# Delta rule: masks ahead of scaling, finer waits, input read back by quarters, the next program's first weight slot multiplied in its tail

**Profile.** The page is one execution under the profiler, slowest core; times in us unless marked ns, Lnnn a source line. Parts: engine busy times, 40 slices in busy tenths (PEclk is TensorE's granted clock), DMA queues, the critical chain, the costliest instruction groups (busy, mean ns, idle before and its releaser), DMA issues. The chain is left out here.

```text
span 2674.5 us, 37409 instructions
## 1 busy us (share of the span) xinstructions
PE 2513.5 (94%) x15022; PEld 2147.2 (80%) x15022; DVE 1428.7 (53%) x2011; ACT 751.7 (28%) x1205; POOL 1295.4 (48%) x417
## 2 busy tenths in 40 slices
PE   7999999998998999998999998988889999959997
PEld 5888888887897888786888876878878898948775
DVE  5687787378664652035111216365453153459997
ACT  5101000134202422024100114334431011137874
POOL 1455465432642067774777775552336776610000
PEclk9999999999999999998999998998899999979998
DMA  7233443224211022231223234210022322539994
GB/s 276 101 139 134 163 144 118 100 69 169 79 63 35 20 95 95 94 130 64 94 86 110 85 104 163 79 64 2 2 80 95 127 95 80 214 138 396 372 372 169
DMA packets 57030, 335.47 MB, mean 125 GB/s; under 512 B 7124, under 2 KB 8276, under 8 KB 27648
## 3 DMA queue, kind: packets, MB, share of 16 engines
q1 hardware_dynamic: 55312, 327.84, 33.6%
q0 software_dynamic: 1584, 5.78, 0.5%
HBM read 315.23 MB, written 22.07 MB: 126 GB/s over the span
## 5 line engine op out<-in xcount | busy, mean ns | idle before, releaser
L189 POOL TENSOR_TENSOR whi<-raw,one_col 128x2048 fp32r<-128x2048 f32 (+4 forms) x155 | 519.4, 3351 | 805.9 <-PE bank L209 662.6
L192 POOL TENSOR_TENSOR wlo<-raw,whi 128x2048 fp32r<-128x2048 f32 (+4 forms) x155 | 682.8, 4405 | 12.2
L358 DVE SCALAR_TENSOR_TENSOR cond_junk<-cond_ring,cond_rows 128x1024 f32<-128x1024 f32 x112 | 237.6, 2121 | 15.8 <-DMA cond_ring<-w_ada_rows_dram 7.7
L207 PE MATMUL bank<-uh_a,whi 128*128 128x512 f32 (+1 forms) x704 | 237.7, 338 | 2.6 <-DVE ul_a L554 1.4
L208 PE MATMUL bank<-ul_a,whi 128*128 128x512 f32 (+1 forms) x704 | 237.4, 337 | 0.0
L209 PE MATMUL bank<-uh_a,wlo 128*128 128x512 f32 (+1 forms) x704 | 236.9, 337 | 0.0
L4000 DVE TENSOR_TENSOR moe_wl<-moe_raw,moe_wh 128x2048 fp32r<-128x2048 f32 x84 | 189.5, 2284 | 7.2 <-DMA xs_scratch<-moe_tok,moe_dest 5.4
L3936 ACT ACTIVATE moe_wh<-moe_raw 128x2048 fp32r<-128x2048 f32 x84 | 159.8, 1912 | 25.6 <-PE bank L3911 19.7
L207 PEld LDWEIGHTS bank<-uh_a,whi 128*128 128x128 f32 x704 | 134.0, 190 | 17.9 <-issue 3.6
L207 PE MATMUL bank<-uh_b,whi 128*128 128x512 f32 x352 | 138.9, 395 | 7.9 <-DVE ul_b L1073 6.9
L209 PEld LDWEIGHTS bank<-uh_a,wlo 128*128 128x128 f32 x704 | 133.9, 190 | 14.1
(11 more groups left out here) (641 smaller groups left out, 6413.4 us busy)
## 6 DMA issues: line engine op xcount, KB each, us to landing
moe_raw<-moe_w_dram SPq DMA_DIRECT2D x84, 1024.0 KB, 7.7
cond_ring<-w_ada_rows_dram SPq DMA_DIRECT2D x56, 512.0 KB, 3.6
raw<-gu_a_dram SPq DMA_DIRECT2D x22, 1024.0 KB, 6.0
raw<-gu_b_dram SPq DMA_DIRECT2D x22, 1024.0 KB, 4.8
raw<-wqkv_dram SPq DMA_DIRECT2D x12, 1024.0 KB, 4.8
raw<-dn_b_dram SPq DMA_DIRECT2D x16, 704.0 KB, 4.1
n_ada<-w_ada_dram SPq DMA_DIRECT2D x8, 1024.0 KB, 19.6
raw<-wv_dram SPq DMA_DIRECT2D x8, 1024.0 KB, 4.8
```

The lines of the kernel that those rows point to most:

```text
L189: e.nc.gpsimd.tensor_tensor(e.whi[p][:, 0:f], e.raw[p][:, 0:f], e.one_col[:, 0:1].to_broadcast([P, f]), ALU.mult).then_inc(e.w_hi, 1)
L192: e.nc.gpsimd.tensor_tensor(e.wlo[p][:, 0:f], e.raw[p][:, 0:f], e.whi[p][:, 0:f].bitcast(F32), ALU.subtract).then_inc(e.w_split, 1)
L207: e.nc.tensor.matmul(out, wh, xh, start=first, stop=False)
L358: V.scalar_tensor_tensor(self.junk[:, :], w[:, :], 1.0, self.rows[:, s, :], ALU.mult, ALU.mult, accum_out=e.mods[:, n0 + u, s:s + 1]).then ...
```

**Starting point.**

| what | us |
|---|---|
| median of 3 runs | 2676.83 (2673.25 to 2684.01) |
| the profiled execution | 2676.32, span 2674.5 |
| PE busy, whole span | 2513.5 (94%) |
| PE busy in 1820 to 1860, 1860 to 1900, 1900 to 1940, 1940 to 1980 | 36.10, 36.62, 34.86, 34.52 of 40 each |
| granted clock in these four | 0.86, 0.87, 0.91, 1.00 |
| GpSimd busy in these four | 14.52, 12.34, 14.43, 7.52 |
| PE idle in the tail (four gaps from 1963 to 1977) | 2.01, 0.69, 0.69 and 0.87 |

**Computes.**

```python
q, k, v = jnp.split(jax.nn.silu(causal_depthwise_conv(qkv, conv_w)), 3, axis=-1)
a_mat = jnp.where(strict, jnp.einsum("bnhtk,bnhsk->bnhts", k_beta, k) * decay, 0.0) + eye
u = solve(a_mat, v_beta)                                # triangular solves by chunk
w = solve(a_mat, k_beta * jnp.exp(g_cum)[..., None])
def step(state, inp):
    v_new = u_c - jnp.einsum("bhtk,bhkv->bhtv", w_c, state)
    out = jnp.einsum("bhtk,bhkv->bhtv", q_c, state) + jnp.einsum("bhts,bhsv->bhtv", qk_c, v_new)
    state = state * gl_c[..., None, None] + jnp.einsum("bhsk,bhsv->bhkv", k_c, v_new)
    return state, out
o = o * lax.rsqrt(jnp.mean(o * o, axis=-1, keepdims=True) + NORM_EPS) * dn_norm_g
o = o * jax.nn.silu(z)                                  # z = u @ w_z
y_dn = o @ w_dn_out
```

**Modification.** Four things. GpSimd makes the next chunk's masks of levels 1 and 2 ahead of the scaling of this chunk. Some waits of TensorE stand later and are for less: the broadcast matmuls of `prep` no longer wait for `n_ready` and `qk_ready`, the first half's `outputs` neither, and `first_turn` of the next chunk is issued inside level 6, ahead of `updates`. The read-back is in quarters, the high parts as soon as `prep` is over, each low part behind its chunk's `scaled`. In the tail TensorE also multiplies slot `b`, the first of `wz2`, in five pieces (16 products of three passes), with slot `b + 1` split by GpSimd in the same program; and the semaphores of this program are cleared by ScalarE instead of GpSimd.

```diff
@@ -96,13 +96,13 @@
         assert offset + size <= LIMIT, (self.name, name, offset + size - LIMIT)
         return self.nc.alloc_sbuf_tensor_at(f"{self.name}_{name}", shape, dt, offset=offset)
 
-    def close(self):
+    def close(self, eng=None):
 
         if self.e.block is not None:
             self.e.open_stages.append(self)
             return
         for s in self.used:
-            self.nc.gpsimd.sem_clear(s)
+            (eng or self.nc.gpsimd).sem_clear(s)
         for s in self.e.cleared:
             self.nc.release_semaphore(s)
         self.e.cleared = self.used
@@ -119,14 +119,14 @@
 
 
 @contextlib.contextmanager
-def one_block(e):
+def one_block(e, reset=None):
 
     with e.nc.Block() as block:
         e.block, e.open_stages = block, []
         yield
     e.block = None
     for stage in e.open_stages:
-        stage.close()
+        stage.close(reset)
 
 
 def slots(eng, a, b, body, straight=False):
@@ -1353,8 +1353,8 @@
 
 
     def __init__(self, seg, pe_body, act_body=None, dve_body=None, ready=None, act_start=None, dve_start=None,
-                 sp_start=None, sp_end=None, stages=(), straight=False, pe_end=None):
-        self.straight, self.pe_end = straight, pe_end
+                 sp_start=None, sp_end=None, stages=(), straight=False, pe_end=None, begun=0):
+        self.straight, self.pe_end, self.begun = straight, pe_end, begun
         self.seg, self.pe_body, self.act_body, self.dve_body, self.ready = seg, pe_body, act_body, dve_body, ready
         self.act_start, self.dve_start, self.sp_start, self.sp_end, self.stages = (
             act_start, dve_start, sp_start, sp_end, stages)
@@ -1381,6 +1381,7 @@
             r.pe_body(pe, p, i, ready).then_inc(e.slot_done, 1)
 
         a, b = START[r.seg]
+        a += r.begun
         if r.ready is not None:
             slots(pe, a, a + 1, lambda *s: body(*s, ready=lambda k: r.ready(pe, k)))
             a += 1
@@ -2391,6 +2392,24 @@
                    ready=ready, stages=(st,)), running.acc
 
 
+class ReadBack:
+
+    def __init__(self, e, xh, xl):
+        self.e, self.st, self.xh, self.xl = e, Stage(e, "back"), xh, xl
+        self.landed = [self.st.sem(f"in{k}") for k in range(4)]
+
+    def load_high(self, sp, k):
+        kk = slice(2 * k, 2 * k + 2)
+        sp.dma_start(self.xh[:, kk, :].bitcast(F32), self.e.dram["uh_s"][:, kk, :]).then_inc(self.landed[k], 16)
+
+    def load_low(self, sp, k):
+        kk = slice(2 * k, 2 * k + 2)
+        sp.dma_start(self.xl[:, kk, :].bitcast(F32), self.e.dram["ul_s"][:, kk, :]).then_inc(self.landed[k], 16)
+
+    def wait(self, eng, k):
+        eng.wait_ge(self.landed[k // 2], 32)
+
+
 class DeltaRows:
 
 
@@ -2486,7 +2505,7 @@
                                      self.e.bank[4][:, 0:NCH * 4 * DNH]).then_inc(self.col_ready, 1)
 
 
-def project_delta(e, xh, xl, QF, KF, KT_, VT, GR, RQ, CN, CK, front, rows, at, R, SEL, COL, GL, LMASK, DMASK, areas, reload):
+def project_delta(e, xh, xl, QF, KF, KT_, VT, GR, RQ, CN, CK, front, rows, at, R, SEL, COL, GL, LMASK, DMASK, areas, back):
 
 
 
@@ -2507,7 +2526,7 @@
     NQK = DNH
     conv_w = PARAM_AT["conv_w_2"]
     kept_before = lambda i: 2 * max(0, i - NQK // 2)
-    sp_span, pool_span = feed_ahead(e, b)
+    sp_span, pool_span = feed_ahead(e, b, 1)
 
     def target(i, n):
         m = 2 * i + n
@@ -2604,13 +2623,17 @@
             sp.dma_start(DMASK[:, :], e.dram["decay_mask"]).then_inc(s["mask_in"], 16)
             sp.dma_start(e.dram["uh_s"], xh[:, :, :].bitcast(F32)).then_inc(spilled, 16)
             sp.dma_start(e.dram["ul_s"], xl[:, :, :].bitcast(F32)).then_inc(spilled, 16)
-            feed_sp(e, sp, (sp_span[0] + 1, sp_span[1]))
+            feed_sp(e, sp, (sp_span[0] + 1, sp_span[1] - 1))
             sp.wait_ge(spilled, 32)
             sp.wait_ge(s["mask_in"], 32)
             wait(sp, "prep", ALL)
             wait(sp, "scores", 2)
-            wait(sp, "scaled", ALL)
-            reload(sp)
+            for k in range(4):
+                back.load_high(sp, k)
+            for k in range(4):
+                wait(sp, "scaled", 2 * k + 2)
+                back.load_low(sp, k)
+            feed_sp(e, sp, (sp_span[1] - 1, sp_span[1]))
 
         @block.gpsimd
         def _(pool):
@@ -2643,25 +2666,29 @@
             feed_pool(e, pool, (pool_span[0], b))
             wait(pool, "mask_in", 32)
             lowest(0, 0)
-            feed_pool(e, pool, (b, pool_span[1]))
+            feed_pool(e, pool, (b, b + 1))
             lowest(0, 1)
             for x in range(2):
                 level(0, 1, x)
             pool.wait_ge(e.slot_done, b)
             pool.wait_ge(kept, 2 * (NS - NQK // 2))
             pool.wait_ge(spilled, 32)
+            for x in range(2):
+                level(0, 2, x)
             for it in range(NCH):
-                for m in range(1, LEVELS):
+                for m in range(2, LEVELS):
                     if m + 1 < LAST:
                         for x in range(2):
                             level(it, m + 1, x)
                     if m in (3, 5) and it + 1 < NCH:
                         lowest(it + 1, m // 2 - 1)
+                if it + 1 < NCH:
+                    for m in (1, 2):
+                        for x in range(2):
+                            level(it + 1, m, x)
                 for x in range(2):
                     scale(it, x)
-                if it + 1 < NCH:
-                    for x in range(2):
-                        level(it + 1, 1, x)
+            feed_pool(e, pool, (b + 1, pool_span[1]))
 
         @block.tensor
         def _(pe):
@@ -2701,8 +2728,9 @@
                         pe.wait_ge(squared, 2 * NQK)
                     if c == 1:
                         wait(pe, "xt1", 2)
-                    wait(pe, "n_ready", 2 * c + x)
-                    wait(pe, "qk_ready", 2 * c + x)
+                    if c == 1 and x == 0:
+                        wait(pe, "n_ready", 2)
+                        wait(pe, "qk_ready", 2)
                     wait(pe, "dec", 2 * c + x)
                     if x == 0:
                         wait(pe, "s_ready", 2 * (c - 3) + 1)
@@ -2717,6 +2745,8 @@
             def prep_products(c, x):
                 kk, qk, _ = prep_banks(c, x)
                 cc = slice(c * P, (c + 1) * P)
+                wait(pe, "n_ready", 2 * c + x)
+                wait(pe, "qk_ready", 2 * c + x)
                 for n in range(4):
                     h = 4 * x + n
                     nc.tensor.matmul(head(kk, n), KF[:, h, cc], KF[:, h, cc], start=True, stop=True)
@@ -2825,9 +2855,8 @@
                 inter, intra, upd = out_banks[x]
                 cc = slice(c * P, (c + 1) * P)
                 wait(pe, "v_ready", 2 * c + 2)
-                wait(pe, "n_ready", min(2 * (c + 2) + 2, ALL))
-                wait(pe, "qk_ready", min(2 * (c + 2) + 2, ALL))
                 if x:
+                    wait(pe, "qk_ready", min(2 * (c + 2) + 2, ALL))
                     wait(pe, "i_ready", 2 * c + 1)
                     wait(pe, "o_ready", 2 * c + 1)
                 for n in range(4):
@@ -2836,10 +2865,27 @@
 
             def updates(c, x):
                 _, intra, upd = out_banks[x]
+                wait(pe, "n_ready", min(2 * (c + 2) + 2, ALL))
                 for n in range(4):
                     nc.tensor.matmul(head(intra, n), head(QK[c % 3][x], n), head(VN[x], n), start=True, stop=True)
                     last = nc.tensor.matmul(head(upd, n), head(KD[x], n), head(VN[x], n), start=True, stop=True)
                 last.then_inc(s["o_psum"], 1)
+
+            def next_product(lo, hi):
+
+                if lo == 0:
+                    pe_slot_begin(e, pe, b)
+                    wait(pe, "xt_ready", step(NCH - 1, LAST, 1) + 1)
+                p = b % 2
+                for j in range(lo, hi):
+                    k, n = j // 2, j % 2
+                    if j % 4 == 0:
+                        back.wait(pe, k)
+                    at = (n * KT + k) * P
+                    last = three_pass(e, e.bank[2 * p + n][:, :], e.whi[p][:, at:at + P], e.wlo[p][:, at:at + P],
+                                      back.xh[:, k, :], back.xl[:, k, :], k == 0, k == KT - 1)
+                if hi == 2 * KT:
+                    last.then_inc(e.slot_done, 1)
 
             for i in range(NS):
                 slots(pe, g0 + i, g0 + i + 1, fm(2, between=(lambda: early_scores(i - NS + 2)) if i >= NS - 2 else None,
@@ -2866,6 +2912,8 @@
                         prep(nxt, m // 2)
                     if d >= 0:
                         if m == 2:
+                            if it == NCH:
+                                next_product(0, 4)
                             keys(d, 0)
                         if m == 4:
                             values(d, 0)
@@ -2874,18 +2922,24 @@
                     if c < NCH:
                         for x in range(2):
                             right(c, m, x)
+                    if m == LAST and nxt < NCH:
```

(33 more changed lines are left out.)

**Forecast.** The prediction took TensorE to bound the kernel, busy 34.5 to 36.6 of every 40 us in the delta rule. It summed 6 us (chunk waits) and 6 us (hand-over) to 12 off 2676.8, so 2665 us, range 2656 to 2674.

**Effect.** The kernel now needs 1.2% less time.

The kernel after takes 2645.92 us (2641.24 to 2650.04, 4 runs) against 2678.39 us before (4 runs); the ratio is 0.9876, 95% interval 0.9857 to 0.9895. The profiled execution has a span of 2642.2 us, 32.3 less than before. TensorE's mean granted clock went from 0.969 to 0.974.

A forecast was written before the change was run, and what follows sets the result against it.

The forecast's parts named there:

- both terms of the sum: 6 us from TensorE's waits inside the chunks and 6 us from the hand-over, 12 us off 2676.8.
- The waits, counted as 8.5 us: In the chunks, TensorE's waits of 5.8 us for masks and 2.7 us for decayed products go; 6 us of them won.
- The discount for the levels' way through ScalarE and VectorE: In the chunks, only 6 of the 8.5 us counted, since each level still goes through ScalarE and VectorE.
- The clock, taken as a risk: A denser TensorE gets a lower clock, already 0.86 to 0.91 in three of four stretches, costing more than the masks bring.
- The hand-over, 5 to 7 us: Between programs, slot b moves into the tail and slot b + 1 starts earlier; a net 5 to 7 us off.
- The tail was to grow by 6 to 7 us: Slot b's 11 us fill the tail's gaps (4.3 us) and lengthen the tail by 6 to 7 us.
- where 8 were counted: At the hand-over, slot b + 1 starts at about 1989 instead of 1996.9, 8 us off.
- VectorE's chain ahead of the square root: At the hand-over, an 18 us chain, half of it slow operations beside GpSimd's splits, which may now be done by then.
- not at 2008 as the forecast had it: At the hand-over in the kernel before, slot b + 2, the third, was put as starting at 2008.
- a condition that the banks come early: At the hand-over, slot b + 2 needs slot b's banks, freed after the square root; expected at about 2001 to 2003.
- its strongest rival: VectorE's chain stays 18 us, banks come at 2009, hand-over gain is lost and clock falls: about 2681 us; no separate chance given.
- its other half: Second part of that rival: a denser TensorE gets a lower clock that costs more than the masks bring.

**Why the prediction was wrong.**

The forecast was 2665 us, 12 less, within 2656 to 2674; measured are 2645.9, 32.5 less. The direction was right and both terms of the sum were too small, the first by far.

**The main cause** of the gain is in the chunks of the delta rule. With the masks made earlier and TensorE's waits moved, and the hand-over left as it was, the kernel took 2655.1 us against 2678.1, 23.0 less. It has two halves that go together: TensorE stands idle far less there, and its granted clock no longer falls behind that idle time. From the first mask to the last scaling the kernel after is 23.3 us shorter (169.9 to 146.6): TensorE's busy time is 12.2 us less for the same matmuls, its idle time 11.2 us less. In the second chunk an experiment separates them: 46.1 us before, 41.9 with the same waits filled with spare matmuls (clock 0.89 to 1.00), 36.7 with the waits gone.

- *The waits, counted as 8.5 us, of which 6 would be won.* Too small: TensorE's idle time fell by 11.2 us (20.4 to 9.2). The count began at 1826 and so left out a wait of 3.1 us ahead of the broadcasts of chunk 1, from 1815.6 on, which is of the very kind that the change removes:

```profile
PE bank L2715 <- DVE delta_qk L3083: 3.1, 1, 3.1
```

  The discount for the levels' way through ScalarE and VectorE was wrong too: no other wait of that size came in their place, and the largest that is left, for ScalarE's part of a level, is 2.4 us from 1826 on, where it was 2.3.
- *The clock, taken as a risk: a denser TensorE might be granted less.* This step had the sign wrong, and it is where the largest part went missing, about 12 of the 20.5 us. The profile of before had it: the granted 0.86 to 0.91 was a mean of 1.00 and 0.50, and half clock stood behind or inside idle time, as at 1882.9, behind a wait of 2.8 us. Denser work brought 1.00. That idle time is a cause, and not only a neighbour, is shown by the kernel in which every wait stayed and was filled with matmuls: 4.9 us less (1.6 to 8.6), with more work, and low clock, counted as (1 − mean clock) × span over ten runs, 9.4 ± 3.4 us less. The Trainium skill, "TensorE: Matmul & The Clock Gate", section "HAM oscillation — how this bites in real kernels", describes waits between bursts after which each burst starts at the low clock. The second chunk before agrees; two profiles in which a wait of 3.5 us at the hand-over had 1.00 behind it do not.
- *The two parts of it add up.* The forecast took masks and waits as separate sums. Masks alone gave 9.8 us, TensorE's waits alone 7.2, both 23.0. With the waits alone TensorE only came earlier to the masks and stood 8.6 us for them instead of 5.8, and low clock did not shrink.
- *The hand-over, 5 to 7 us.* The mechanism was right and the size too small. The order was as forecast: the 11 us of the first slot of `wz2` fill the tail's gaps, the second slot is split by then, and the banks decide. Two terms were off. The tail was to grow by 6 to 7 us and grew by 3.5 (from the last scaling to the next program's first matmul 18.6 us before, 22.1 after), so the second slot began 11.2 us earlier (33.2 to 22.1 us behind the last scaling), where 8 were counted. And VectorE's chain ahead of the square root, forecast to lose part of its slow operations, lost all of them (9.4 us from the start of the statistics to the last small operation, 18.4 before), so TensorE still waited only 1.0 us for the banks. At equal clock the hand-over gives 9.9 us (45.5 against 55.4 us from the last scaling to the end of the third slot). Against the kernel before it is 12.4, as there the 3.5 us wait had 0.50 clock behind it: the second slot took 13.5 us and not 11, and the third began at 2010.4, not at 2008 as the forecast had it. By the medians the hand-over is 9.2 (2655.1 to 2645.9).
- *What carries the hand-over.* The forecast made it a condition that the banks come early, with GpSimd's split begun at once, and an experiment bears it out. With the semaphores cleared by GpSimd again and the rest as in the kernel after, it took 2658.1 us. VectorE's chain was 18.4 us again, TensorE waited 10.0 us for the banks, and the slot multiplied in the tail brought nothing (56.0 us against 55.4). This is the case that the forecast named as its strongest rival, the chain staying at 18 us and the gain of the hand-over given back; its other half, a lower clock that costs more than the masks bring, came in no run.

What stays open: where a low stretch falls does not follow from what TensorE did just before. Of three profiles with the same TensorE code from the first chunk on (waits alone, masks and waits, and after), two kept 1.00 through chunk 1 and one fell to 0.50 for 14 us, and the kernel after with the clears put back fell there as well; the idle gaps just ahead were 0.4 to 0.7 us each in those that fell and in those that did not. Nor did each wait bring one: 3.5 us of idle at the hand-over had 0.50 behind it before and none with masks and waits. And filling the broadcasts' waits beside the new masks moved the median by 0.2 us only, where 4 to 7 were expected. That idle time costs clock is shown; how much a given wait costs in a given run is not.

**What to carry to other kernels.**

Where the granted clock of a stretch is a mean below 1.00, cut the stretch fine enough to see its two levels before you decide what it means, and look at what TensorE did where the low one begins: a wait there may cost about twice its length (9.4 us for 5.2 us of waits in the second chunk). Waits that hide one another have to be removed together, so price them as a set and take the window wide enough to hold all of them. When a slot is moved earlier, follow what frees its banks: here a housekeeping job on the wrong engine (clearing semaphores on GpSimd) puts splits over VectorE's small operations and takes the whole gain of the earlier slot back (56.0 us against 55.4).

**What the hardware showed.**

- A VectorE `tensor_tensor` of 128x32 took 0.19 us with GpSimd idle and 4.39 and 3.52 us beside its splits, and ended with the GpSimd instruction. The Trainium skill, "SBUF — State Buffer", section "Who interferes with whom", says that a VectorE operation with two inputs in SBUF contends with a GpSimd operation that reads SBUF, and calls the shared ports an exclusive lock; the rows agree.
- The granted clock has two levels in the windows, 1.00 and 0.50. Which stretches are low differs between profiles of the same TensorE code: of four, chunk 1 ran at 1.00 in two and at 0.50 for 14 us in the other two.
- A stretch at half clock cost less than half its length: 14 us of it, counted as 6.8 us, made the delta rule 5.0 us longer in one of two profiles with the same TensorE code (151.6 and 146.6), with TensorE busy 5.7 us more and idle 0.6 us less.
